# Last norm's row totals moved from GpSimd to VectorE and PSUM, its shift added by DMA one chunk earlier

### What is the reference?

```python
h = jnp.einsum('btd,df->btf', x, ffn_w_up)
h, new_ffn = causal_dwconv(ffn_hist, h, ffn_conv_w, ffn_conv_b)
hu, hg = jnp.split(h, 2, axis=-1)
f = jnp.einsum('btf,fd->btd', jax.nn.silu(hg) * hu, ffn_w_down)   # D_FF = 5504, D_MODEL = 2048
x = layer_norm(ALPHA * x + f, ln2_g, ln2_b)                       # mean and variance over D_MODEL
```

### What does the change do?

GpSimd's running totals go. VectorE keeps both totals in PSUM (`row_sum`, `sq_sum`), for rows 0 to 14 in the order in which they become final; ScalarE copies them out, and TensorE multiplies only the totals and the last row and its square, all behind the last product. The shift is measured at block 12 in place of block 24, copied out with its sign turned, and added to two rows at a time by eight accumulating DMAs, issued by GpSimd at blocks 17 to 24. So that PSUM banks 0 to 3 are free for the totals, the blocks use banks 4 to 7: the bank for the long sum alternates between 4 and 5, the other two (6, 7) are shared by all blocks. The 16 first tiles start at the third pair of banks.

```diff
-D_BANKS = ((0, 1, 2), (4, 5, 3))
+A_BANKS, B_BANK, C_BANK = (4, 5), 6, 7
+SHIFT_AT = 12
+        def d_bank(b, s):
+            return (A_BANKS[b % 2], B_BANK, C_BANK)[(0, 1, 0, 2, 0, 2, 0)[s]]
...
@@ TensorE: first tiles, banks
-                elif d == 2:
+                elif d == 0:
                     pe.wait_ge(c11_made, FT)
                     pe.wait_ge(c21_made, FT)
-                elif d == 3:
+                elif d == 1:
                     pe.wait_ge(c12_made, FT)
...
-                            mm = pe.matmul(acc[:, d % 4, h, 0:HD], ...
+                            mm = pe.matmul(acc[:, (d + 2) % 4, h, 0:HD], ...
...
-                if s == 0 and b == 0:
-                    pe.wait_ge(f_out, N_FIRST - 2)
-                if s == 0 and b == 1:
-                    pe.wait_ge(f_out, N_FIRST - 1)
+                if s == 0 and b < 2:
+                    pe.wait_ge(f_out, N_FIRST - 3)
...
+                if s == 1:
+                    pe.wait_ge(f_out, N_FIRST - 2)
+                    if b:
+                        pe.wait_ge(down_added, done - N_PROD + 2)
+                if s == 3 and b:
+                    pe.wait_ge(down_added, done - N_PROD + 6)
@@ TensorE: shift and statistics
-                if b == LAST8:
-                    pe.wait_ge(down_added, N_PROD * (LAST8 - 8 + 1))
+                if b == SHIFT_AT:
+                    pe.wait_ge(f_out, N_FIRST)
+                    pe.wait_ge(down_added, N_PROD * 9)
                     pe.wait_ge(x1_added, 16 * 8)
-                    stat(3, 2, resid[:, 0, :], D_CUT).then_inc(shift_mm, 1)
+                    stat(0, 2, resid[:, 0, :], D_CUT).then_inc(shift_mm, 1)
                 for s in range(N_PROD):
-                    if b == N_BLOCKS - 1 and s == N_PROD - 1:
-                        pe.wait_ge(down_added, N_PROD * b + 2)
-                        ln_stats_begin(2)(4)
                     down_product(b, s)
-            ln_stat_tile(2, 0)
-            ln_stats_end(2)
+            pe.wait_ge(sum_copied, 1)
+            stat_term(0, ln_sum2, D_CUT, True, False)
+            pe.wait_ge(down_added, row_final(KT - 1))
+            stat_term(0, resid[:, last_row(KT - 1), :], D_CUT, False, True).then_inc(stat_mm, 1)
+            pe.wait_ge(sum_copied, 2)
+            stat_term(1, ln_sq2[:, 0, :], D_CUT, True, False)
+            pe.wait_ge(squared, CT + KT)
+            stat_term(1, sq2[:, (KT - 1) % 2, :], D_CUT, False, True).then_inc(stat_mm, 1)
@@ ScalarE
-                    if b == LAST8 and s == 1:
-                        shift_out(2, 3, ln_shift2)
-                    if b > LAST8 and s in (0, 2):
-                        square(2 * (b - LAST8 - 1) + s // 2)
+                    if b == SHIFT_AT and s == 1:
+                        shift_out(2, 0, halves(neg_shift[:, :]), -1.0)
+                    if b > LAST8 and s in (0, 1):
+                        square(2 * (b - LAST8 - 1) + s)
             square(KT - 2)
+            sum_copy(0, ln_sum2, row_total, KT - 2)
+            sum_copy(1, ln_sq2[:, 0, :], sq_summed, KT - 2)
             square(KT - 1)
@@ VectorE
-                if b >= LAST8:
-                    dve.wait_ge(down_shifted, shifts_before(b, s))
+                if b >= LAST8 and s == 0:
+                    dve.wait_ge(down_shifted, 16 * (i + 1))
...
-                dve.tensor_tensor(resid[:, m, D0:], resid[:, m, D0:], ln_shift2[:, D0:], ALU.subtract).then_inc(down_shifted, 1)
+            def row_sum(q):
+                dve.wait_ge(down_added, row_final(q))
+                r = halves(resid[:, last_row(q), D0:])
...
+                    dve.wait_ge(row_total, q - 1)
+                    dve.tensor_tensor(AL(0, 2), AL(0, 2), r, ALU.add).then_inc(row_total, 1)
+            def sq_sum(q):
+                dve.wait_ge(squared, CT + q + 1)
...
+                    dve.wait_ge(sq_summed, q - 1)
+                    dve.tensor_tensor(AL(1, 2), AL(1, 2), halves(sq2[:, q % 2, D0:]), ALU.add).then_inc(sq_summed, 1)
...
-                    if LAST8 <= b < N_BLOCKS - 1 and s in (4, 5):
-                        shift_row(b - LAST8 + 1 + 8 * (s - 4))
+                    if b > LAST8 and s in (1, 2):
+                        q = 2 * (b - LAST8 - 1) + s - 1
+                        if q:
+                            row_sum(q)
+                    if b > LAST8 and s in (3, 4):
+                        q = 2 * (b - LAST8 - 1) + s - 3
+                        if q:
+                            sq_sum(q)
+            row_sum(KT - 2)
+            sq_sum(KT - 2)
             add_product(N_BLOCKS - 1, N_PROD - 1)
@@ GpSimd
-            def sums(q):
-                pool.wait_ge(down_added, row_final(q))
-                if q:
-                    pool.wait_ge(sum_added, 2 * q)
-                pool.tensor_tensor(ln_sum2[:, D0:], ln_sum2[:, D0:], resid[:, last_row(q), D0:], ALU.add).then_inc(sum_added, 1)
-                pool.wait_ge(squared, CT + q + 1)
-                pool.tensor_tensor(ln_sq2[:, 0, D0:], ln_sq2[:, 0, D0:], sq2[:, q % 2, D0:], ALU.add).then_inc(sum_added, 1)
+            def add_shift(i):
+                pool.wait_ge(down_added, N_PROD * (LAST8 - 7 + i))
+                if i:
+                    pool.wait_ge(down_shifted, 16 * i)
+                else:
+                    pool.wait_ge(shift_ready, 3)
+                pool.dma_start(resid[:, i:KT:8, D0:], neg_shift[:, :].unsqueeze(1).broadcast_to([P, 2, D_TOK]),
+                               accum_op=ALU.add).then_inc(down_shifted, 16)
...
-                if b > LAST8:
-                    for q in range(2):
-                        sums(2 * (b - LAST8 - 1) + q)
+                if LAST8 - 7 <= b <= LAST8:
+                    add_shift(b - LAST8 + 7)
```

More of the change, by code:

```diff
@@ L123 @@
 BANKS = (0, 2, 1, 3)
-POOLED = KT - 2
 LATE_SUBS = (3, 6, 9, 12, 15)
@@ L218, in build @@
         par = keep("par", [P, N_PARAMS])
+        neg_shift = at("neg_shift", [P, D_TOK], F32, (keep.at - (N_PARAMS - PARAM_AT["ffn_b"]) * 4 + 31) // 32 * 32)
         ident = keep("ident", [P, P])
@@ L272, in build @@
         sq2 = at("sq2", [P, 2, TOK], F32, spare_slots(1))
-        ln_shift2 = at("ln_shift2", [P, TOK], F32, spare_slots(2))
         ln_rstd2 = at("ln_rstd2", [P, TOK], F32, spare_slots(2, 1))
@@ L280, in build @@
         ln_mus, ln_sums = (ln_mu, ln_mu, ln_mu2), (ln_sum, ln_sum, ln_sum2)
-        ln_shifts, ln_sqs, ln_rstds, sqs = (None, ln_shift1, ln_shift2), (ln_sq1, ln_sq1, ln_sq2), (ln_rstd1, ln_rstd1, ln_rstd2), (sq1, sq1, sq2)
+        ln_sqs, ln_rstds, sqs = (ln_sq1, ln_sq1, ln_sq2), (ln_rstd1, ln_rstd1, ln_rstd2), (sq1, sq1, sq2)
         ff = Region(r1, big)
@@ L429, in build @@
         var_ready, std_ready, centred, mean_off, scaled, xn_ready, cut_hi, ln_out = sem("var_ready"), sem("std_ready"), sem("centred"), sem("mean_off"), sem("scaled"), sem("xn_ready"), sem("cut_hi"), sem("ln_out")
-        shift_mm, shift_ready, sum_added = sem("shift_mm"), sem("shift_ready"), sem("sum_added")
+        shift_mm, shift_ready = sem("shift_mm"), sem("shift_ready")
         attn_out, row_shifted, row_added, row_squared, row_summed = sem("attn_out"), sem("row_shifted"), sem("row_added"), sem("row_squared"), sem("row_summed")
@@ L450, in build @@
         down_added, down_shifted, y_ready = sem("down_added"), sem("down_shifted"), sem("y_ready")
+        row_total, sq_summed, sum_copied = sem("row_total"), sem("sq_summed"), sem("sum_copied")
         dve_step, act_step, pool_step = sem("dve_step"), sem("act_step"), sem("pool_step")
@@ L953, in stat_term @@
                 return mm
[L955 to L976, removed]
             def up_row(hi, lo, j, k, start, stop):
@@ L1058, in first_tile @@
                         for h in range(2):
-                            mm = pe.matmul(acc[:, d % 4, h, 0:HD], wt[:, t * P:(t + 1) * P], x[:, t, h * HD:(h + 1) * HD],
+                            mm = pe.matmul(acc[:, (d + 2) % 4, h, 0:HD], wt[:, t * P:(t + 1) * P], x[:, t, h * HD:(h + 1) * HD],
                                            start=t == 0 and q == 0, stop=t == F_TILES - 1 and q == 2)
@@ L1079, in down_product @@
                 n, j, c = DOWN0 + N_PROD * b + s, ORD[s], b // 8
-                a = D_BANKS[b % 2][(0, 2, 0, 1, 0, 1, 0)[s]]
+                a = d_bank(b, s)
                 pe.wait_ge(up_lo, n + 1)
@@ L1193, in attn_part, with shift_out @@
                                ACT.Copy).then_inc(attn_hi_ready, 1)
-            def shift_out(which, a, dst):
+            def shift_out(which, a, dst, sign=1.0):
                 act.wait_ge(shift_mm, which + 1)
-                act.activation(halves(dst[:, toks(which)]), AL(a, which), ACT.Copy).then_inc(shift_ready, 1)
+                act.activation(dst, AL(a, which), ACT.Copy, scale=sign).then_inc(shift_ready, 1)
             def conv_squares(j):
@@ L1227, in _ @@
             head_step(0, LOOP_A, True, first=True)
-            shift_out(0, 3, conv_shift)
+            shift_out(0, 3, halves(conv_shift[:, toks(0)]))
```

(30 more changed lines are left out.)

### What does the profiler show before the change?

How to read it: one execution, slowest core, us unless ns; L and a number is a source line. 1 busy time by engine, 2 the same in 40 slices (tenths; PEclk the granted TensorE clock), 3 DMA queues, 4 the chain that set the end, 5 groups by cost and what they waited for, 6 DMA issues and landing times. The chain is left out here.

```text
span 2113.0 us, 42487 instructions
## 1 busy us (share of the span) xinstructions
PE 2014.9 (95%) x15637; PEld 1982.1 (94%) x15645; DVE 1683.3 (80%) x2498; ACT 1019.3 (48%) x1526; POOL 475.6 (23%) x576
## 2 busy tenths in 40 slices
PE   8999999899995999999999999999999999999884
PEld 8999999799995999999999999999999999999874
DVE  3788888767589877777777778777768989898997
ACT  4344444423465545454555545554446444445334
POOL 0112222120540222222121212222120221111354
PEclk9999999799998999999999999999999999999998
DMA  6332222123666676767676777767676998777542
GB/s 219 107 80 74 75 73 77 43 61 95 189 177 196 183 192 178 187 179 191 182 185 182 182 190 181 193 175 191 180 184 184 247 224 217 182 208 195 142 121 98
DMA packets 121046, 338.94 MB, mean 160 GB/s; under 512 B 14388, under 2 KB 24884, under 8 KB 120944
## 3 DMA queue, kind: packets, MB, share of 16 engines
q1 hardware_dynamic: 94176, 259.88, 38.2%
q0 software_dynamic: 25616, 75.73, 20.8%
q10 hardware_dynamic: 1152, 1.96, 0.2%
HBM read 313.55 MB, written 23.97 MB: 160 GB/s over the span
## 5 line engine op out<-in xcount | busy, mean ns | idle before, releaser
L982 PE MATMUL acc<-comb,w_hi 128*128 128x274 f32 x4816 | 926.5, 292 | 26.4 <-DVE comb L2054 18.0
L982 PEld LDWEIGHTS acc<-comb,w_hi 128*128 128x128 f32 x4816 | 763.5, 190 | 28.7 <-issue 12.3
L982 PE MATMUL acc<-comb,w_lo 128*128 128x274 f32 x2408 | 697.0, 289 | 0.0
L982 PEld LDWEIGHTS acc<-comb,w_lo 128*128 128x128 f32 x2408 | 460.5, 191 | 0.0
L1088 PE MATMUL acc<-comb,w_hi 128*128 128x272 f32 x2240 | 430.4, 291 | 20.8 <-DVE w_lo L2192 13.3
L1088 PEld LDWEIGHTS acc<-comb,w_hi 128*128 128x128 f32 x2240 | 355.6, 191 | 25.8 <-DVE w_lo L2192 18.7
L1088 PE MATMUL acc<-comb,w_lo 128*128 128x272 f32 x1120 | 325.3, 290 | 0.0
L1358 ACT ACTIVATE w_hi<-sum 128x1024 fp32r<-128x1024 f32 x172 | 182.3, 1060 | 223.7 <-PE acc L982 119.1
L2004 DVE TENSOR_TENSOR w_lo<-sum,w_hi 128x1024 fp32r<-128x1024 f32 x172 | 210.5, 1224 | 91.2 <-ACT w_hi L1358 88.1
L2004 DVE TENSOR_TENSOR w_lo<-raw_a,w_hi 128x1024 fp32r<-128x1024 f32 x127 | 155.0, 1221 | 104.2 <-ACT w_hi L1358 104.1
L1088 PEld LDWEIGHTS acc<-comb,w_lo 128*128 128x128 f32 x1120 | 212.8, 190 | 0.0
(11 more groups left out here) (281 smaller groups left out, 3337.4 us busy)
## 6 DMA issues: line engine op xcount, KB each, us to landing
raw_a<-w_up SPq DMA_DIRECT2D x127, 512.0 KB, 6.3
stage<-w_stream SPq DMA_DIRECT2D x90, 512.0 KB, 3.6
sum<-w_up POOLq DMA_DIRECT2D x89, 512.0 KB, 7.3
sum<-w_up SPq DMA_DIRECT2D x88, 512.0 KB, 3.6
d_a<-w_down SPq DMA_DIRECT2D x96, 320.0 KB, 4.5
act_spill<-prod_f SPq DMA_DIRECT2D x43, 272.0 KB, 6.6
d_s<-w_down SPq DMA_DIRECT2D x32, 320.0 KB, 3.8
d_s<-w_down POOLq DMA_DIRECT2D x32, 320.0 KB, 6.8
```

What stands on the lines that cost most here:

```text
L982: mm = pe.matmul(bank(BANK_OF[j]), wt[:, k * P:(k + 1) * P], prod_comb(j, k, b), start=start and q == 0, stop=stop and q == 2, skip_group_ ...
```

### How fast was the old version?

| | |
|---|---|
| median of three runs | 2115.59 us (2114.03 to 2119.82) |
| the profiled execution | 2114.63 us, span 2113.0 us |
| TensorE matmul busy | 2014.9 us (95%) |
| VectorE busy | 1683.3 us (80%) |
| ScalarE busy | 1019.3 us (48%) |
| GpSimd busy | 475.6 us (23%) |
| granted TensorE clock, mean | 0.981 |
| granted clock and matmul busy, 1792 to 1840 us | 1.00, 48.00 of 48 us |
| granted clock and matmul busy, 1984 to 2032 us | 0.94, 41.71 of 48 us |
| granted clock and matmul busy, 2032 to 2080 us | 0.96, 39.89 of 48 us |

### What happened to the run time?

Run time went down by 1.2%.

| | before | after |
|---|---|---|
| median | 2114.81 us (2113.01 to 2119.82, four runs) | 2090.44 us (2088.41 to 2091.68, four runs) |
| ratio | | 0.988, 95% interval 0.9861 to 0.9899 |
| span of the profiled execution | 2113.0 us | 2088.9 us |
| VectorE busy | 1683.3 us | 1660.5 us |
| GpSimd busy | 475.6 us | 439.6 us |

What follows compares the result with a forecast made beforehand. TensorE was taken to set the pace until VectorE falls behind. Terms -23 - 2 - 2 + 3 + 1 = -23 us gave 2092.5 us, range 2085 to 2106 us.

Steps and rivals of the forecast that it cites:

- The mechanism: Last stretch: without GpSimd sums and VectorE shift subtractions, the long low weight parts and most TensorE idle time go.
- -23 us for the pace of the last 45 products: Last stretch: 45 products return from 2.43 to the undisturbed 1.91 us each, ending 23 us earlier.
- -2 us for the blocks ahead of them: Earlier part of the last chunk: perhaps 2 us more gained.
- -2 us for statistics: Ahead of the last product: eight statistics matmuls, 1.83 us, go off the path.
- +3 us for stalls: Last blocks: 3 us of stalls put back because VectorE's load fits with nothing to spare.
- +1 us for transfers and banks: Accumulating shift transfers in the third chunk, 544 KB each, and rotated bank order cost perhaps 1 us.
- The tail: Behind the last product: 3.68 us should stay about as long, sixteen matmuls waiting for squares and copies instead.
- VectorE's load: Per block: four added sums, 2.9 us, bring VectorE to 13.3 us against TensorE's 13.4 us.
- The rival: GpSimd queue: eight shift transfers each delay the weight sum behind by 8 us; 41 us slower, 2157 us; slower given 0.04.

### Why was the prediction right?

The prediction was 2092.5 us, 23 us faster; measured was 2090.44 us, 24 us faster. The mechanism was right. The size came out close in part by luck. The sum was -23 us for the pace of the last 45 products, -2 us for the blocks ahead of them, -2 us for statistics, +3 us for stalls and +1 us for transfers and banks. In the traces the last 45 products with the statistics became 26.9 us shorter, the blocks ahead of them gained nothing, and no stalls came; the first product started 1.8 us later, the tail grew by 0.8 us, and 0.2 us lies between: 24.1 us. What the sum missed on one side it nearly missed on the other.

**The main cause.** In the kernel before, GpSimd's 28 additions of 544 columns held VectorE's instructions that read two SBUF inputs; the low parts of the weights came late, and TensorE stood idle. This was shown from both sides. With nothing changed in the kernel before but the width of those additions, 4 columns in place of 544, it took 2089.39 us, the whole gain, and the low parts fell from 1452 to 823 ns (mean, 1965 to 2056 us). With the totals put back on GpSimd in the new kernel, it took 2107.84 us: 17 of the 24 us were gone again, 1.83 us of them statistics matmuls ahead of the last product. The other 7 us stay gained there, with the shift no longer on VectorE. The shift subtractions were held too, 1534 ns each beside the wide additions and 716 ns beside the narrow ones, which may be a part of these 7 us; it was not run by itself.

Once the additions are off GpSimd, everything else that the change does (the shift by DMA, the totals in PSUM, the shared banks) adds up to nothing that can be measured: 2089.39 us without any of it, 2090.44 us with all of it. Between the traces of these two, 1.83 us less of statistics stands against a first block product that starts 2.1 us later and a tail that is 0.8 us longer.

The mechanism shows in single instructions, in the new kernel with the totals back on GpSimd: a low part that met two GpSimd additions took 3.75 us instead of 0.82 us, while adds with a PSUM input stayed at 0.43 us beside running additions. The Trainium skill, page "SBUF — State Buffer", section "SBUF: two separate sides", says that VectorE and GpSimd share a port pair that is locked for a whole instruction, and that a VectorE instruction with two SBUF inputs takes part in it against a GpSimd one that reads SBUF; the traces here agree on which instructions are held, with 3.75 us for the one kind and 0.43 us for the other.

**The product pace: right, with two slips that cancel.** The prediction took 45 products, from 1975 to about 2084 us, back from 2.43 to 1.91 us each, 23 us, and 2 us for the earlier part of the last chunk. But the 45 are VectorE's adds. TensorE's matmuls in that stretch are 438 with the high weights and 219 with the low ones, 657 in all; at 15 a product these are 43.8 products. The row of the 219 (1975 to 2113 us, all of them ahead of 2084.27 us):

```profile
L1088 PE MATMUL acc<-comb,w_lo 128*128 128x272 f32 x219 | 65.1, 297 | 0.0
```

And the stretch holds the 1.83 us of statistics, which the sum then takes off once more. Without both slips the same working gives 109.3 - 43.8 x 1.91 = 25.6 us, statistics included, where the prediction had 23 + 2 = 25 us. Measured, the last 45 products with the statistics went from 111.7 to 84.8 us, 26.9 us less, 1.88 us a product. The earlier part of the last chunk gave nothing: its first eleven products took 22.8 us before and after.

Over all blocks it is 17.2 us less idle time and 8.0 us less matmul time. The second goes mostly with the granted clock. From 1984 to 2032 us it was 0.94 on average before, so a part of that stretch was at the lower level of 1.2 GHz, and 1.00 after, all of it at 2.4 GHz. With the totals back on GpSimd the clock was 1.00 too, and 6.0 of the 8.0 us of matmul time stayed away, though TensorE was busy only 40.85 us of those 48, against 41.71 us before. So idle time alone doesn't settle the clock; why it fell in the one and not in the other is open.

**The statistics ahead of the last product: right, but counted twice.** The 1.83 us are gone from the chain; the 23 us of the pace held them already.

**The tail and the start: left out.** The tail was put down as unchanged. From the last product's end to the end of the span it is 29.5 us against 28.7 us. Another 1.8 us is lost ahead of the first block product, which the sum doesn't have; 1.4 us of it stands already at the first norm, in code that the change doesn't touch.

**VectorE's load: the step that failed.** The prediction added durations, seven low parts, seven adds, two weight sums and four totals, to 13.3 us against 13.4 us a block, called it a fit with nothing to spare, and put 3 us of stalls back. No such stalls came: TensorE was idle 1.2 us in the last 105 us of blocks. With the shift added to VectorE's load as well, where the same count gives about 14.7 us a block, the kernel took 2089.13 us, and TensorE was busy 90.00 of 90 us. Instructions that follow each other on VectorE overlap: start to start they are 0.73, 0.35 and 0.64 us apart, for durations of 0.81, 0.43 and 0.72 us. By these steps the load is 7 x 0.73 + 7 x 0.35 + 2 x 0.73 + 4 x 0.64 = 11.6 us, and 12.9 us with the shift. TensorE takes 13.1 us a block when it never waits (385 matmuls in 48 us, 105 in a block), so both fit.

**The shift's transfers: small, as said.** One microsecond was allowed for them and the banks. The rival, that each holds up the weight sum behind it, 41 us slower in all, did not happen. The transfers took longer than the 8 us that I estimated, as the issues of 1845 to 1955 us show (engine, count, KB each, median us to landing), after:

```profile
resid<-neg_shift POOLq DMA_DIRECT2D x7, 544.0 KB, 10.5
...
d_s<-w_down POOLq DMA_DIRECT2D x8, 320.0 KB, 7.3
...
d_s_odd<-w_down POOLq DMA_DIRECT2D x8, 320.0 KB, 6.1
```

and before:

```profile
d_s<-w_down POOLq DMA_DIRECT2D x8, 320.0 KB, 7.4
...
d_s_odd<-w_down POOLq DMA_DIRECT2D x8, 320.0 KB, 5.3
```

The weight sums land nearly as fast as without them, and TensorE was busy 106.79 us from 1842 to 1950 us both before and after. Without the shift the kernel took 2087.84 us, which the intervals don't part from the 2090.44 us with it, so the one microsecond itself is neither confirmed nor refuted.

### What carries over to other kernels?

Before work is moved to GpSimd to relieve VectorE, look whether VectorE's instructions beside it read two SBUF inputs: compare the mean duration of one group in a stretch with and without GpSimd's work. A busy share hides this, since a held instruction counts as busy; count instructions completed in the stretch. And judge whether an engine has room left by its start-to-start times, not by the sum of durations.

### What was not expected of the hardware?

- A hold can last longer than one GpSimd instruction: 3.75 us for a 0.82 us VectorE instruction, across two additions of 1.74 and 1.72 us. GpSimd's additions start close behind each other (2040.37 and 2041.69 us), and the VectorE instruction ended only at 2044.11 us, behind the second. So the loss comes in lumps, and slack of 3 us a block on average absorbed little of it.
- Consecutive VectorE instructions overlap by 0.08 us, so the sum of their durations goes over the engine's busy time: VectorE carried a count of 14.7 us a block in blocks of 13.2 us (716 matmuls in 90 us, 105 in a block). The Trainium skill, page "Perfetto Trace Analysis", section "Optimizing Scalar/DVE Operations", says that the profiled latency is longer than the busy time since its last part overlaps with the next instruction; the traces here agree.
- A fall of the granted clock was not tied to idle time alone: 0.94 with 41.71 us of 48 busy in the kernel before, 1.00 with 40.85 us of 48 in the new kernel with the totals back on GpSimd. In the kernel before it was at 0.50, the 1.2 GHz level, at 1984, 1998 and 2038 us, each time close behind one long wait of TensorE: 2.60 us, 1.95 us and 2.61 us. Another wait of 2.61 us, until 2019.03 us, had no fall behind it. In the other kernel the longest wait was 1.90 us, and the clock stayed at 1.00. This is a hint, not a rule. The stretches (columns: length, busy us of TensorE's matmuls, its weight loads, VectorE, ScalarE and GpSimd, granted clock, DMA share, GB/s):

```profile
1984.00:1986.00 2.00, 2.00 (x10) 2.00 (x11) 2.00 (x5) 0.26 (x1) 0.00 (x0) 0.50 0.00 0
1998.00:2000.00 2.00, 2.00 (x11) 2.00 (x11) 2.00 (x3) 0.00 (x0) 1.23 (x1) 0.50 0.03 9
2038.00:2040.00 2.00, 2.00 (x11) 2.00 (x11) 1.83 (x4) 1.17 (x2) 0.00 (x0) 0.50 0.04 12
2019.00:2025.00 6.00, 5.97 (x47) 5.97 (x48) 5.26 (x10) 2.62 (x5) 0.00 (x0) 1.00 0.33 96
```
